# A bidirectional recurrence layer on 8 cores: state products moved behind the value projections, the first slot begun among the last jobs, one block prepared on another engine, output weights in other places

## The chip, the cores and the metric

The kernel runs on the 8 cores of one Trainium2 chip. Each core handles one half of the sequence of one batch element (4 elements, 2 halves), and no data pass between cores. The metric is the device time of the slowest core, in microseconds (us). Each core has TensorE (matrix products, here PE), VectorE (DVE), ScalarE (ACT), GpSimd (POOL) and SyncE (SP), each with a program of its own; they meet through semaphores. SP and POOL also start the transfers (DMA).

## What is computed

The reference, cut to its path for one layer:

```
h = rmsnorm(x, norm_w) * (1 + scale) + shift          # scale, shift, gate from silu(c) @ w_ada
p = h @ w_in                                          # 9 groups of 1024 columns
q, v, k_f, g_f, k_b, g_b = hgrn_prep(p)               # f = lb + (1 - lb) * sigmoid(z), k = 1 - f, g = log f
s_f, s_b = states of both directions after the 256 context tokens
o = scan_forward(q, k_f, v, g_f, s_f) + scan_backward(q, k_b, v, g_b, s_b)   # S_t = diag(f_t) S + k_t v_t^T
y_hg = o * rsqrt(mean(o^2)) * onorm_w * silu(gate_hg)
y_cv = bg * conv3(cg * h_cv) * silu(gate_cv)
y = concat(y_hg, y_cv) @ w_out
out = rmsnorm(x + gate * y, final_norm_w)
```

D is 1024, there are 8 heads of width 128 and 4096 tokens per sequence. A core owns 2048 tokens; of the other 2048 (the "pre" tokens) it needs only the state that they leave in one direction.

## The kernel before

**Stage P** computes the states with which the owned tokens start. Tokens come in blocks of 512: four pre blocks, the context (256 tokens), then the four own blocks, which are only normalised here. Each of these nine is a "preparation" p (0 to 8): load x into one of two tiles `xt`, squares (ACT, `squares`), their sum by a product with ones (PE, `ssq`), Ln and Exp for the reciprocal root (ACT, `rstds`), multiplication (DVE, `mult`), scale and shift (ACT, `affine`). The products of stage P are 48 **jobs** n, one per block and head. The first 24 and one in three of the rest are pre blocks; the rest are context jobs, forward (with values) and backward (`own` false, no values of their own). A job is: gate projection z (PE, L315), sigmoid (ACT, L394), forget factor (POOL `forget`, L533), running product (DVE `scan`), keys (DVE `keys`, L452), transposition of the keys (PE `keysT`, L283, then DVE `keys_copy`, L444), value projection (PE, L329), and the state product of keys and values (PE `outer`, L296). PE works in program order: z(n), outer(n-3), sums of squares, values(n), keysT(n-2). The tables `sq_jobs` and `ma_jobs` say in which job the squares and the multiplications and affines of each preparation lie; `rs_job` follows from the first. After the last job PE still runs outer(45), keysT(46), outer(46), keysT(47), outer(47), and DVE copies the four state banks to `Sst` (L512).

**Stage C** walks over 32 units (8 heads times 4 own blocks) in **slots** s. Slot s holds the projections of unit n = s (gate g, z0, z1, values v, queries q), the convolution of unit m = s-1 (gt, h, cg, bg), and the attention and output of unit t = s-4. A projection is 8 products of 128x512 (`proj`, L703) or 32 of 128x128 (`proj_v`, L710). All projections go round a ring of three PSUM banks, and PE waits until the reader of a bank's last content is done (`take_bank`, `freed_by`). Keys are transposed by DMA from SP's queue (`turn_F`, `turn_G`). The slots end with the output products (L830).

The last own block (preparation 8, block 0, first needed in slot 3) is made ready in stage C: its squares on ACT at the end of slot 0 (L864), its sums on PE in slot 1 (L698), Ln and Exp on ACT in slot 1, 8 multiplications and 4 affines on DVE at the end of slot 1 (L1083, L1087), 4 affines on ACT in slot 2 (L874). The branch gate is made piece by piece on DVE (L1095, `ga_slots` [3, 3, 3, 4, 5, 6, 7, 8]), from weights that SP loads, with one Silu of c on ACT in slot 2 (L924).

Every engine but PE starts stage C with `after_stageP`, which waits for all 48 state products and the four state copies. POOL loads the output weights in four groups of 4 rows (`load_wo`, L1224): group 0 in slot 29, groups 1, 2 and 3 in slots 30, 31 and 32, always behind `states_F` and ahead of the convolution's first tap `acc` (L1312). In slot 32 DVE's program begins with `taps(30)`, which reads that `acc`.

## Time and profile before

| what | us |
|---|---|
| times of three runs | 959.83, 960.0, 1100.55 |
| the profiled execution | 959.5 |
| span of its slowest core (core 2) | 958.5 |
| spans of the 8 cores | 951.9 to 958.5 |
| PE busy | 888.8 |
| DVE busy | 663.3 |
| ACT busy | 546.8 |
| POOL busy | 376.2 |

The third run above is one in which the chip ran disturbed; the others agree within 0.2 us. Some 1.0 us of the profiled execution lies outside its span. Stage P ends at about 249 us, stage C's slots run to about 828 us and the rest is the output.

### The profile page before, as it was taken

What the parts mean: (1) busy time and instruction counts of PE and PEld (TensorE: products, weight loads), DVE (VectorE), ACT (ScalarE), POOL (GpSimd) and SP (SyncE); (2) the same over time, 40 slices, a digit from 0 to 9 for tenths busy, and PEclk for the clock granted to TensorE, in tenths of its full rate; (3) what the DMA queues carried; (4) which work ended last, traced back from release to release, by engine and by line L of the source; (5) the groups of instructions that cost most, each with busy time, mean ns of one, the idle gap of its engine ahead of it and who ended that gap; (6) DMA issues with size and microseconds to landing.
All of it is one profiled execution on the core that took longest, in us unless ns stands there. A gap on an engine that the chain in (4) does not pass through costs nothing.

```text
span 958.5 us, 21927 instructions; the slowest of 8 cores (951.9 to 958.5 us)
## 1 busy us (share of the span) xinstructions
PE 888.8 (93%) x6548; PEld 514.7 (54%) x6548; DVE 663.3 (69%) x1266; ACT 546.8 (57%) x922; POOL 376.2 (39%) x564
## 2 busy tenths in 40 slices
PE   6888998987787999999999999999999999699996
PEld 3756666666443555555555555555555555344442
DVE  1657876777556788888777777878777777445433
ACT  4337777786466566665665666656666666222231
POOL 0213432233112444544545435445355364333432
PEclk9999999999999999999999999999999999999998
DMA  8898578430301225034033043142143134735432
GB/s 280 203 193 248 82 176 168 93 106 23 132 13 17 94 37 92 18 55 73 18 61 68 18 73 56 21 75 52 24 72 51 23 61 82 162 97 165 146 137 106
DMA packets 62853, 87.99 MB, mean 92 GB/s; under 512 B 37521, under 2 KB 37521, under 8 KB 61713
## 3 DMA queue, kind: packets, MB, share of 16 engines
q1 hardware_dynamic: 47922, 57.22, 21.0%
q0 software_dynamic: 14816, 29.36, 19.0%
q8 instruction: 57, 0.93, 0.4%
q14 instruction: 58, 0.48, 0.2%
HBM read 99.15 MB, written 8.39 MB: 112 GB/s over the span
## 4 chain that ended last, share of the span: by engine, by line
PE 74%; DMA 8%; issue 5%; DVE 5%; ACT 5%; POOL 1%; SPq 1%; DVEq 0%; ACTq 0%; POOLq 0%
PE pb L703 42%; PE pb L830 11%; PE pb L710 5%; PE pb L329 4%; DMA s_wzb<-w_ss 3%; PE pb L315 3%; DMA s_xt<-x_pre 2%; PE pb L740 1%; DVE s_xt L413 1%; DVE s_Ep L461 1%; DMA s_wpa<-w_pa 1%; DMA s_hT_own<-w_out 1%; PE pb L256 1%; ACT L354 1%; PE pb L296 1%
## 5 line engine op out<-in xcount | busy, mean ns | idle before, releaser
L703 PE MATMUL pb<-s_hT_own,s_wh 128*128 128x512 bf16 x1024 | 244.2, 383 | 4.4 <-ACT s_cgt L893 2.3
L703 PE MATMUL pb<-s_hT_own,s_wc 128*128 128x512 bf16 x1024 | 238.0, 381 | 7.1 <-ACT s_vh L930 4.5
L703 PEld LDWEIGHTS pb<-s_hT_own,s_wc 128*128 128x128 bf16 x1024 | 98.6, 98 | 117.9 <-issue 10.8
L703 PEld LDWEIGHTS pb<-s_hT_own,s_wh 128*128 128x128 bf16 x1024 | 98.3, 99 | 114.9 <-issue 10.3
L1267 POOL TENSOR_TENSOR s_ymixT<-s_acc,s_cgt 128x512 bf16<-128x512 f32 x32 | 40.7, 1272 | 224.9 <-DVE s_acc L1115 224.9
L533 POOL TENSOR_SCALAR s_fp<-s_sgp,s_noml 128x512 f32<-128x512 f32 (+1 forms) x48 | 47.7, 993 | 140.4 <-ACT s_sgp L394 130.5
L830 PE MATMUL pb<-s_hT_own,s_ymixT 128*128 128x512 bf16 x384 | 89.3, 382 | 3.5 <-DMA s_hT_own<-w_out 3.5
L903 ACT ACTIVATE s_sg<-pb 128x512 f32<-128x512 f32 x64 | 38.2, 597 | 89.4 <-PE pb L703 89.4
L893 ACT ACT_TABLE_LOAD x32 | 41.1, 1283 | 68.2 <-PE pb L703 68.2
L315 PE MATMUL pb<-s_hTp,s_wpa 128*128 128x512 bf16 x256 | 64.1, 393 | 4.6 <-DMA s_wpa<-w_pa 2.5
L329 PE MATMUL pb<-s_wpa,s_hTp 128*128 128x128 bf16 x1024 | 65.3, 224 | 2.9 <-DMA s_wpa<-w_pa 2.3
L1012 DVE SCALAR_TENSOR_TENSOR s_UG<-s_UG,s_rG,pb 128x128 f32<-128x128 f32 x120 | 41.6, 347 | 37.2 <-POOL s_SpG L1255 23.8
L329 PEld LDWEIGHTS pb<-s_wpa,s_hTp 128*128 128x128 bf16 x1024 | 61.8, 101 | 8.0 <-issue 4.7
L998 DVE SCALAR_TENSOR_TENSOR s_UF<-s_UF,s_rF,pb 128x128 f32<-128x128 f32 x120 | 41.6, 347 | 35.3 <-POOL s_SpF L1242 21.0
L1276 POOL TENSOR_SCALAR s_sg<-s_sg,s_nhoml,s_homl 128x512 f32<-128x512 f32 x64 | 49.6, 777 | 38.9 <-ACT s_sg L903 38.9
L830 PEld LDWEIGHTS pb<-s_hT_own,s_ymixT 128*128 128x128 bf16 x384 | 37.8, 99 | 50.1 <-issue 5.9
L710 PE MATMUL pb<-s_wh,s_hT_own 128*128 128x128 bf16 x1024 | 62.4, 219 | 0.0
L710 PEld LDWEIGHTS pb<-s_wh,s_hT_own 128*128 128x128 bf16 x1024 | 58.7, 98 | 0.9
L1312 POOL TENSOR_SCALAR s_acc<-s_u,s_convw 128x512 f32<-128x512 f32 x32 | 36.0, 1125 | 52.0 <-DVE s_u L1144 52.0
L1056 DVE TENSOR_TENSOR_SCAN s_BB<-s_scanmask,s_BB 128x260 f32<-128x260 bf16 x64 | 47.1, 736 | 10.0 <-ACT s_BB L911 9.8
L1057 DVE TENSOR_TENSOR_SCAN s_BB<-s_scanmask,s_BB 128x260 f32<-128x260 bf16 x64 | 50.8, 794 | 0.0
L1255 POOL TENSOR_SCALAR s_SpG<-s_UG,s_rG 128x128 bf16<-128x128 f32 x120 | 42.6, 371 | 16.9 <-DVE s_UG L1012 16.5
(174 smaller groups left out, 1660.5 us busy)
## 6 DMA issues: line engine op xcount, KB each, us to landing
s_wh<-w_hd POOLq DMA_DIRECT2D x8, 1280.0 KB, 11.6
s_xt<-x_pre SPq DMA_DIRECT2D x16, 512.0 KB, 9.5
s_wc<-w_cv POOLq DMA_DIRECT2D x8, 1024.0 KB, 10.0
s_xt<-x_own SPq DMA_DIRECT2D x16, 512.0 KB, 4.1
s_wc<-x_res SPq DMA_DIRECT2D x11, 512.0 KB, 3.8
out<-s_wc SPq DMA_DIRECT2D x11, 512.0 KB, 2.7
s_ymixT<-w_ga SPq DMA_DIRECT2D x8, 512.0 KB, 7.2
s_wpa<-w_pa POOLq DMA_DIRECT2D x7, 512.0 KB, 21.4
```

Of the source, the lines that this page charges most:

```text
L315: mm = e.matmul(pb[n % 2][:, 0:N], lhsT=wpa[:, h, 0, j, :] if d == 0 else wzb[:, h, j, :], rhs=hT[:, j, 0:N], start=(j == 0), stop=(j == K ...
L329: mm = e.matmul(pb[2][:, i * 128:(i + 1) * 128], lhsT=hT[:, j, i * 128:(i + 1) * 128], rhs=wpa[:, h, 1, j, :], start=(j == 0), stop=(j == ...
L533: e.tensor_scalar(out=fp[n % 2][:, f0:f0 + N], in0=sgp[n % 2][:, 0:N], scalar1=noml[:, d, h:h + 1], scalar2=1.0, op0=ALU.mult, op1=ALU.add ...
L703: mm = e.matmul(bank[:, :], lhsT=w[:, j, :], rhs=hT_own[:, b, j, :], start=(j == 0), stop=(j == KD - 1))
L710: mm = e.matmul(bank[:, x * 128:(x + 1) * 128], lhsT=hT_own[:, b, j, x * 128:(x + 1) * 128], rhs=w[:, 4, j, :], start=(j == 0), stop=(j == ...
L830: mm = e.matmul(bank[:, :], lhsT=ymixT[:, mi, i * 128:(i + 1) * 128], rhs=wo4[mi // 4][:, mi % 4, hf * HALF:(hf + 1) * HALF], start=(k == ...
L998: e.scalar_tensor_tensor(out=UF[:, v % 4, :], in0=cur, scalar=rF[n % 2][:, c % 4:c % 4 + 1], in1=PPF[:, (c % 4) * 128:(c % 4 + 1) * 128], ...
L1012: e.scalar_tensor_tensor(out=UG[:, v % 4, :], in0=cur, scalar=rG[hd % 2][:, c:c + 1], in1=PPG[:, (c % 4) * 128:(c % 4 + 1) * 128], op0=ALU ...
L1056: e.tensor_tensor_scan(out=X0, data0=scanmask[:, :], data1=X0, initial=0.0, op0=ALU.mult, op1=ALU.subtract).then_inc(S["v_sc2"], 1)
L1057: e.tensor_tensor_scan(out=X1, data0=scanmask[:, :], data1=X1, initial=0.0, op0=ALU.mult, op1=ALU.add).then_inc(S["v_sc2"], 1)
L1255: e.tensor_scalar(out=SpG[:, k, :], in0=cur, scalar1=rG[hd % 2][:, c:c + 1], scalar2=0.0, op0=ALU.mult, op1=ALU.add).then_inc(S["g_SG"], 1)
L1276: e.tensor_scalar(out=sg[:, k, :], in0=sg[:, k, :], scalar1=nhoml[:, d, hd:hd + 1], scalar2=homl[:, d, hd:hd + 1], op0=ALU.mult, op1=ALU.a ...
```

## The change

- In stage P `outer(n-3)` moves behind the value projection of job n. `outer` and `keysT` (now `keys_turned`) become functions that stage C can call too.
- The squares of preparation 1 move from jobs 2 and 3 to jobs 4 and 5, its multiplications and affines from jobs 5 and 6 to job 7, all 8 of each. Of preparation 2 the squares begin in job 8 in place of job 7. SP loads x of preparation 1 after the third head's weights have landed, in place of the second's.
- The last three state products and two transpositions of keys move into slot 0, behind g, z0 and z1. ACT, DVE, POOL and SP no longer wait for state products and copies ahead of stage C, only for the last z and value projections.
- The squares of preparation 8 are made by DVE in slot 0, ahead of its scans; the sums follow PE's last projection of slot 0; the multiplications and DVE's affines come at the end of slot 0, ACT's Ln and Exp late in slot 0 and its affines in slot 1. The Silu of c moves to slot 1, between two functions of the same table. `ga_slots` becomes [1, 2, 3, 4, 5, 6, 7, 8], SP's loads for it come one unit earlier.
- Output weights: group 1 lies in `wc[0]` and is loaded together with group 0 in slot 29, groups 2 and 3 in slots 30 and 31. Each load of POOL now also waits for `d_kG`, that the transposed keys of unit t = s-3 have landed. The residual tiles move to block 2 of `hT_own`; SP issues `turn_G(29)` ahead of the first two residual loads.

```diff
-        sq_jobs = {1: [2, 2, 2, 2, 3, 3, 3, 3], 2: [7, 7, 8, 8, 9, 9, 10, 10], ...
+        sq_jobs = {1: [4, 4, 4, 4, 5, 5, 5, 5], 2: [8, 8, 8, 9, 9, 9, 10, 10], ...
-        ma_jobs = {1: [5, 5, 5, 5, 6, 6, 6, 6], ...
+        ma_jobs = {1: [7, 7, 7, 7, 7, 7, 7, 7], ...
-            e.wait_ge(S["d_pa1"], 16)
+            e.wait_ge(S["d_pa2"], 16)
             load_x(1)
...
-                if n >= 3:
-                    outer(n - 3)
                 for p, j in at_job(sq_jobs, n - 1):
                     ssq(p, j)
                 if own:
...
+                if n >= 3:
+                    outer(e, n - 3)
                 if n >= 2:
-                    keysT(n - 2)
-            outer(NJ - 3)
-            keysT(NJ - 2)
-            outer(NJ - 2)
-            keysT(NJ - 1)
-            outer(NJ - 1)
+                    keys_turned(e, n - 2)
...
         def after_stageP(e):
-            e.wait_ge(S["p_P"], NJ)
-            e.wait_ge(S["v_S"], 4)
+            e.wait_ge(S["p_z"], NJ)
+            e.wait_ge(S["p_v"], NJP + NH)
...
+                    if n == 0:
+                        e.wait_ge(S["a_sg"], NJ - 1)
                     proj("g", n, w[:, 3], b)
+                    if n == 0:
+                        outer(e, NJ - 3)
+                        keys_turned(e, NJ - 2)
+                        e.wait_ge(S["a_sg"], NJ)
...
                     proj("z0", n, w[:, 1 + dF(hd)], b)
+                    if n == 0:
+                        outer(e, NJ - 2)
+                        keys_turned(e, NJ - 1)
+                        e.wait_ge(S["a_vt"], NJP + NH)
...
                     proj("z1", n, w[:, 2 - dF(hd)], b)
-                if s == 1:
-                    for j in range(KD):
-                        ssq(j)
+                    if n == 0:
+                        outer(e, NJ - 1)
...
                     proj("q", n, w[:, 0], b)
+                    if n == 0:
+                        for j in range(KD):
+                            ssq(j)
...
+            def squares0(j):
+                loaded(e, NPREP, j)
+                e.tensor_tensor(out=sq0[j], in0=x0[:, j, :], in1=x0[:, j, :], op=ALU.mult).then_inc(S["v_sq"], 1)
...
                     states_F(n - 1)
+                if n == 0:
+                    for j in range(KD):
+                        squares0(j)
                 if P1:
                     scans(n, 0)
...
                 if s == U1 - 3:
                     e.wait_ge(S["p_q"], U1 - 4)
+                    e.wait_ge(S["d_kG"], 16 * (s - 2))
                     load_wo(0)
-                if s >= U1 - 2:
+                    e.wait_ge(S["p_bg"], U1 - 4)
+                    load_wo(1)
+                if s in (U1 - 2, U1 - 1):
                     e.wait_ge(S["p_bg"], s - 1)
                     e.wait_ge(S["p_q"], s - 1)
-                    load_wo(s - U1 + 3)
+                    e.wait_ge(S["d_kG"], 16 * (s - 2))
+                    load_wo(s - U1 + 4)
                 if CV:
                     e.wait_ge(S["v_u"], m + 1)
```

## Rows read from the trace of the kernel before

**Rows 1.** Page: busy us of the engines, share of the span, instructions.
```profile
PE 888.8 (93%) x6548; PEld 514.7 (54%) x6548; DVE 663.3 (69%) x1266; ACT 546.8 (57%) x922; POOL 376.2 (39%) x564
```
**Rows 2.** Waits of PE, longest first: in total, times, longest (us).
```profile
PE pb L296 <- DVE s_kts L444: 15.3, 17, 2.2
```
**Rows 3.** PE's timeline, slots 1 to 4.
```profile
269.09 3.53 PE L703 MATMUL pb<-s_hT_own,s_wh 128*128 128x512 bf16 x8 [2.28 <-ACT s_cgt L893]
...
274.18 0.39 PE L729 MATMUL pb<-s_vh,s_ktF 128*128 128x128 bf16 x4
...
298.11 1.89 PE L703 MATMUL pb<-s_hT_own,s_wc 128*128 128x512 bf16 x8 [2.48 <-ACT s_u L917]
...
306.24 3.28 PE L703 MATMUL pb<-s_hT_own,s_wc 128*128 128x512 bf16 x8 [4.51 <-ACT s_vh L930]
...
336.69 0.22 PE L754 MATMUL pb<-s_am,s_vh 128*128 128x128 bf16 x1 [1.53 <-POOL s_SpF L1242]
```
**Rows 4.** Windows: us, busy of PE, PEld, DVE, ACT, POOL, PEclk, DMA share, GB/s.
```profile
300.00:310.00 10.00, 5.49 (x19) 2.03 (x17) 4.15 (x10) 7.51 (x12) 0.55 (x1) 0.83 0.26 14
```
**Rows 5.** PE's timeline, late jobs: start, us, instructions, [idle before <- releaser].
```profile
223.51 0.38 PE L296 MATMUL pb<-s_vt,s_kts 128*128 128x128 bf16 x4 [1.38 <-DVE s_kts L444]
...
231.08 0.27 PE L296 MATMUL pb<-s_vt,s_kts 128*128 128x128 bf16 x2 [1.06 <-DVE s_kts L444]
```
**Rows 6.** DVE's timeline between those two products.
```profile
227.53 1.27 DVE L461 TENSOR_TENSOR_SCAN s_Ep<-s_fp,s_carry,s_ones 128x512 f32<-128x512 f32 x1
...
230.45 0.28 DVE L444 COPY s_kts<-pb 128x256 bf16<-128x256 bf16 x1
```
**Rows 7.** ACT's timeline: squares, gt's Silu, a table load for the Silu of c.
```profile
262.68 4.25 ACT L864 ACTIVATE s_ymixT<-s_xt 128x512 bf16<-128x512 f32 x8
...
268.34 0.60 ACT L893 ACTIVATE s_cgt<-pb 128x512 f32<-128x512 f32 x1
...
300.80 1.28 ACT L924 ACT_TABLE_LOAD   x1
```
**Rows 8.** ACT's timeline, early jobs: the second four affines of preparation 1.
```profile
84.63 3.03 ACT L369 ACTIVATE s_hTp<-s_xt,s_modsb,s_gvec 128x512 bf16<-128x512 f32 x4
```
**Rows 9.** PE's timeline: the last state products and slot 0.
```profile
246.28 0.27 PE L296 MATMUL pb<-s_vt,s_kts 128*128 128x128 bf16 x2 [2.18 <-DVE s_kts L444]
...
249.38 6.60 PE L703 MATMUL pb<-s_hT_own,s_wh 128*128 128x512 bf16 x24 [0.29 <-issue]
```
**Rows 10.** DVE's timeline: state copies, slot 0's first scan, multiplications, affines.
```profile
249.19 2.48 DVE L512 COPY s_Sst<-pb 128x512 f32<-128x512 f32 x4 [0.73 <-PE pb L296]
...
258.72 0.70 DVE L1056 TENSOR_TENSOR_SCAN s_BB<-s_scanmask,s_BB 128x260 f32<-128x260 bf16 x1 [5.79 <-ACT s_BB L911]
...
284.57 4.89 DVE L1083 TENSOR_TENSOR s_xt<-s_xt,s_rs 128x512 f32<-128x512 f32 x8
289.39 1.91 DVE L1087 TENSOR_SCALAR s_hT_own<-s_xt,s_gvec,s_modsb 128x512 bf16<-128x512 f32 x4
```
**Rows 11.** POOL's timeline, slots 31 and 32.
```profile
807.85 0.81 POOL L1224 DMA_DIRECT2D s_hT_own<-w_out  x1
...
825.42 0.70 POOL L1312 TENSOR_SCALAR s_acc<-s_u,s_convw 128x512 f32<-128x512 f32 x1
```
**Rows 12.** PE's timeline around the start of the output.
```profile
824.64 0.22 PE L754 MATMUL pb<-s_am,s_vh 128*128 128x128 bf16 x1 [1.44 <-POOL s_SpF L1242]
...
834.35 1.24 PE L830 MATMUL pb<-s_hT_own,s_ymixT 128*128 128x512 bf16 x5 [3.47 <-DMA s_hT_own<-w_out]
```
**Rows 13.** Page, DMA issues: transpositions for G (last: median us to landing).
```profile
s_ktG<-s_kh SPq DMA_TRANSPOSE x32, 2.5
```
**Rows 14.** DVE's timeline: the first tap of slot 32.
```profile
816.01 0.73 DVE L1112 SCALAR_TENSOR_TENSOR s_acc<-s_u,s_convw,s_acc 128x504 f32<-128x504 f32 x1
```
**Rows 15.** Chain that ended last, its longest pieces: start, us, what.
```profile
813.68 4.28 DMA s_ktG<-s_kh
```
**Rows 16.** Core 0: PE's last product of the first output tile.
```profile
836.88 0.38 PE L830 MATMUL pb<-s_hT_own,s_ymixT 128*128 128x512 bf16 x1 [0.73 <-POOL s_ymixT L1261]
```

More of the change, by code:

```diff
@@ L248, in stageP_sp, with keys_turned, outer @@
                 load_x(p)
+        def keys_turned(e, n):
+            h, d, hT, N, k, own = jobs[n]
+            tb = pb[3][:, :].bitcast(BF16)
+            e.wait_ge(S["v_kh"], n + 1)
+            if n > 0:
+                e.wait_ge(S["v_kt"], n)
+            for i in range(N // 128):
+                tr = e.transpose(out=tb[:, i * 128:(i + 1) * 128], in_=khat[n % 3][:, i * 128:(i + 1) * 128], identity=ident_b[:])
+            tr.then_inc(S["p_kT"], 1)
+        def outer(e, n):
+            h, d, hT, N, k, own = jobs[n]
+            e.wait_ge(S["v_kt"], n + 1)
+            e.wait_ge(S["a_vt"], vidx(n) + 1)
+            if d == 1 and h == 4:
+                e.wait_ge(S["a_ln"], NPREP)
+            bank = pb[(4 if d == 0 else 6) + h // 4]
+            for i in range(N // 128):
+                opens = i == 0 and h % 4 == 0 and (d == 1 or k == 0)
+                closes = i == N // 128 - 1 and k == NBP and h % 4 == 3
+                mm = e.matmul(bank[:, (h % 4) * 128:(h % 4 + 1) * 128], lhsT=kts[n % 2][:, i, :], rhs=vt[vidx(n) % 3][:, i, :],
+                              start=opens, stop=closes)
+            mm.then_inc(S["p_P"], 1)
         def stageP_pe(e):
@@ L274, in stageP_pe @@
                 ada(i)
-            def keysT(n):
-                h, d, hT, N, k, own = jobs[n]
-                tb = pb[3][:, :].bitcast(BF16)
-                e.wait_ge(S["v_kh"], n + 1)
-                if n > 0:
-                    e.wait_ge(S["v_kt"], n)
-                for i in range(N // 128):
-                    tr = e.transpose(out=tb[:, i * 128:(i + 1) * 128], in_=khat[n % 3][:, i * 128:(i + 1) * 128], identity=ident_b[:])
-                tr.then_inc(S["p_kT"], 1)
-            def outer(n):
-                h, d, hT, N, k, own = jobs[n]
-                e.wait_ge(S["v_kt"], n + 1)
-                e.wait_ge(S["a_vt"], vidx(n) + 1)
-                if d == 1 and h == 4:
-                    e.wait_ge(S["a_ln"], NPREP)
-                bank = pb[(4 if d == 0 else 6) + h // 4]
-                for i in range(N // 128):
-                    opens = i == 0 and h % 4 == 0 and (d == 1 or k == 0)
-                    closes = i == N // 128 - 1 and k == NBP and h % 4 == 3
-                    mm = e.matmul(bank[:, (h % 4) * 128:(h % 4 + 1) * 128], lhsT=kts[n % 2][:, i, :], rhs=vt[vidx(n) % 3][:, i, :],
-                                  start=opens, stop=closes)
-                mm.then_inc(S["p_P"], 1)
             for n in range(NJ):
@@ L663, in take_bank @@
             return PRJ[r % 3]
-        wog = [wh[0][:, 0:4 * D]] + [hT_own[:, b, :, :].rearrange("p j t -> p (j t)") for b in range(3)]
+        wog = [wh[0][:, 0:4 * D], wc[0][:, 0:4 * D]] + [hT_own[:, b, :, :].rearrange("p j t -> p (j t)") for b in range(2)]
+        hT2s = hT_own[:, 2, :, :].rearrange("p j t -> p (j t)")
         wo4 = [w.rearrange("p (m d) -> p m d", m=4) for w in wog]
@@ L898, in stageC_act @@
                     e.activation(out=ymixT[:, hd, b * 512:(b + 1) * 512], in_=bank_of("g", n)[:, :], func=AF.Silu).then_inc(S["a_sgg"], 1)
+                    if n == 1:
+                        e.wait_ge(S["d_cb"], 16)
+                        e.activation(out=silu_c, in_=silu_c, func=AF.Silu).then_inc(S["a_si"], 1)
                     for k in range(2):
@@ L919, in stageC_act @@
                     squares(t)
-                if s == 2:
+                if s == 1:
                     for j in range(0, KD, 2):
                         affine0(j)
-                    e.wait_ge(S["d_cb"], 16)
-                    e.activation(out=silu_c, in_=silu_c, func=AF.Silu).then_inc(S["a_si"], 1)
                 if P1:
@@ L932, in stageC_act @@
                     exps(n, 1)
+                    if n == 0:
+                        rstd0()
                 if t >= 0:
                     rstd_heads(t)
-                if s == 0:
-                    for j in range(KD):
-                        squares0(j)
-                if s == 1:
-                    rstd0()
                 if P1:
@@ L1152, in stageC_dve @@
                     queries(n)
-                if s == 1:
+                if s == 0:
                     for j in range(KD):
@@ L1359, in load_x @@
                 elif p < 2:
-                    e.wait_ge(S["p_bg"], U1 - 4)
+                    e.wait_ge(S["p_bg"], U1 - 1)
+                    e.wait_ge(S["p_q"], U1 - 1)
                 else:
@@ L1365, in stageC_sp @@
             for n in range(U1):
-                if n == 3:
+                if n == 2:
                     prepared(e, NPREP, KD - 2)
```

21 lines of the change are left out of this document (8 added, 13 removed).

## The prediction, made before the change was run

> **What bounds the kernel.** I read the page's busy times first, then PE's waits, then PE's timeline from end to end, and for each gap there the timeline of the engine named in it. PE is busy 888.8 of 958.5 us [rows 1], and from about 340 to 816 us its timeline has no gap at all: a slot there is 17.4 us of products back to back. So only PE's gaps and its slow stretches can be won, some 70 us, in three places: the start and the jobs (to 249 us), slots 0 to 4 (249 to 337 us), and the turn to the output (816 to 835 us). The largest entry of the waits is a job's state product waiting for DVE's copy of the keys, 15.3 us in 17 pieces [rows 2]; the others that the change touches come once or twice each. A second cost stands beside a gap: after 4.51 us of idling 8 products took 3.28 us where they normally take 1.89 [rows 3]. The granted clock, 0.83 over the 10 us from 300 [rows 4], is a mixture of its two levels, 1.2 and 2.4 GHz.
>
> **The jobs.** Of the 15.3 us, 3.6 (2.18 + 0.72 + 0.72) lie behind the last job and are counted with slot 0. That leaves 11.7 us in 14 waits. With the values (1.8 us) ahead of the state product, a wait in a job with values looks gone. I don't book it, because of what is late next. Take the pair of [rows 5]. The wait of 1.38 at 223.51 goes, and PE is 1.4 us early. But the product at 231.08 belongs to a backward job, which has no values to put ahead. It waits for the copy at 230.45, which DVE reaches through scan, keys and a multiplication back to back from 227.53 [rows 6], and that chain hangs on ScalarE's Ln, Exp and two table loads, not on PE. So the second wait grows by what the first gave. The same holds at 119 and 124 us: job 16 needs affines whose multiplications DVE reaches at the same time as before. Following all 14 in this way I keep 0.7 us; the ends are 0 and 8.5 us, the sum of the waits in jobs with values.
>
> **Preparation 1, moved back.** Up to 81 us weights and x arrive at the pace of a full DMA; the reordering lets the fourth head's weights come some 2 us sooner, but later weights gate the next jobs. Then the 8 multiplications and 8 affines stand together in job 7, ahead of job 8, whose first products need them. From the end of job 6's values (about 79 to 80 us): copy 0.6, table load 1.28 [rows 7], Ln and Exp 1.3, table load 1.28, sigmoid 0.6, copy of values 0.6 (behind the values of job 7, 84.7), then 8 affines at 0.73 (twice the 3.03 of [rows 8], less overlap) gives 90 to 93 us for the last, and job 8's projection ends there, against 91.3 before. I take 1.0 us lost, with ends of 0.8 won and 2.4 lost.
>
> **Slot 0 begun early.** Before, PE reaches g at 249.38 after three waits [rows 9]. Now g can run at 243.6, z0 at 246, z1 at 248.1; the last state product ends at 250.2, 1.2 us later than before, and slot 0's q ends at 253.6. The gain does not reach the next slot at once. DVE makes four state copies (2.48, [rows 10]) after that product, 0.3 for two small factors, then 8 squares. A square is a product of 128x512 f32, and the nearest row is the 8 multiplications at 4.89 [rows 10]: 250.35 + 2.48 + 0.3 + 4.89 = 258.0. Only then come the scans, which before began at 258.72. So PE idles about 4.5 us behind q, feeding sums, and gt(0) starts near 258.2 in place of 259.33. The 8 squares leave ScalarE (4.25, [rows 7]): Silu of gt(0) moves from 268.34 to about 264.9 (scans 0.7 us earlier, 4.25 of squares less, 1.2 of Ln and Exp more). z1(1) waits for that and for z0(1), so it starts at 266.1 in place of 269.09, at full clock (1.6 us), with the sums of 1.7 us gone from behind it. The state product that follows is at 274.18 before [rows 3] and 267.9 now: **6.3 us won**.
>
> Costed at nothing: the mults and affines, 4.89 + 1.91 on DVE [rows 10], now run from 264.2 to 271.0, hidden by PE's slot 1 with 0.3 us to spare before q(1) needs a bank that DVE frees at 274.8. Without that cover they cost one for one.
>
> At this place a rule speaks against the change. POOL's first tap took 0.70 us alone [rows 11] and 1.4 us in most other slots, beside DVE work. The Trainium skill (SBUF — State Buffer, "SBUF: two separate sides") states that a VectorE instruction with two inputs in SBUF and a GpSimd instruction reading SBUF exclude each other for their full length. The squares have two such inputs and POOL's two key gates fall among them; by that rule the scans would start up to 1.5 us later (an estimate, twice a gate's 0.76) and the win be 4.8 us. The row of 8 multiplications had no POOL work beside it, so it does not decide.
>
> **Slots 2 to 4.** Before, the multiplications and affines of block 0 in slots 1 and 2, and the Silu of c with its table loads (300.80, [rows 7]), make PE wait 2.48 and 4.51 us, and the slow stretch after it costs 1.4 + 0.3 [rows 3]. All of this work now sits a slot earlier or between functions of one table. In slot 2 I find one new wait, g(2) for the branch gate, 0.2 us. **8.5 us won.** In slot 3 the three gate pieces become one (1.3 us each, DVE), which takes away the 1.53 us of slot 4 [rows 3]: **1.5 us won**. The pieces in slots 1 and 2 fall where DVE is idle for 4 us until PE's next state product. SP's four loads, one unit earlier, stand ahead of a transposition that is due 15 us later.
>
> **The output's start.** Group 3 of the weights came last: 3.47 us of waiting at 834.35 [rows 12]. It is now requested some 8 us sooner and that wait goes. But the request stands on POOL ahead of `acc(30)`, and now waits for the transposition of unit t = 28, which needs slot 31's keys. Before, POOL requested group 2 at 807.85 [rows 11] and did `acc` at 809.87. Now it holds from 807.9 until the transposition (issued 813.68) lands. Behind it: request 0.81, `acc` 0.70, then DVE's taps, POOL's convolution and gate products, both state chains, and PE's product at 824.64 [rows 12]. With a landing after 2.5 us (the page's median, [rows 13]) the taps start at 818.2 in place of 816.01 [rows 14]: 2.2 us later, and the whole chain with it. With the 4.28 us that its own chain shows [rows 15] it is 4.0. I take the first, since nothing else is under way then. The Trainium skill (DMA: Bandwidth & Descriptors, "Issuing engines are not separate DMA queues") states that transfers of all issuers interleave on the same 16 engines; before, group 2 was under way beside this transposition, and by that rule the 4.28 would be the price of it. The rows agree, 4.28 beside a median of 2.5. What PE gets: on core 0 (span 958.4), with no wait for weights, the first output tile already ends on POOL's gate product [rows 16], so the whole 2.2 is lost there; on core 2 the 3.47 and a slow stretch of 1.7 go, the chain's 2.2 and a slow stretch before the output come: 0.8 lost. I take **1.7 lost**; the ends are 3 us lost and 2 won.
>
> **Sum** against the profiled execution's 959.5 us (span 958.5 and 1.0 around it, 0.5 below the median of 960.0): -0.7 + 1.0 - 6.3 - 8.5 - 1.5 + 1.7 = -14.3, so 945.2; I say 945.
>
> **Rivals.**
> 1. The forecast, 942 to 949: 0.57.
> 2. The jobs' waits really go: if the backward jobs' waits don't grow (their copy being early enough once PE leads), all 8.5 us of waits in jobs with values are won in place of 0.7, and if POOL's hold is hidden the 1.7 as well: 945.2 - 7.8 - 1.7 = 936; with half of it 940. For it: 14 waits that all name the copy. Against: [rows 6], DVE back to back. 0.18.
> 3. Slot 0 gives nothing: DVE is the chain through slot 0, and squares blocked by POOL, or copies behind a later last product, put the scans 2 to 3 us later, the multiplications lose their 0.3 us of cover, and slot 1 waits again. Then the 6.3 shrinks to about 1: 950.5, and up to 954 with the late ends of preparation 1 and the output. For it: DVE has no gap there from 249 to 271 us. 0.21.
> 4. Slower: the clock. PE idles 4.5 us behind q with only sums trickling in, then pauses again at g(1) and z0(1). If the low level held through slots 1 and 2 (31.6 us of products, which then take twice as long) the price were 31.6 us and the time 977; it decides from 14.3 us of products at the low level. Against: after every gap of before the products were back at their usual 0.22 us within some 3.5 us [rows 3]. 0.04.
> That the change doesn't do what it says is part of 3: "begun among the last jobs" moves g by 5.8 us but gt(0) by 1.
>
> **From cases to numbers.** About 2% (19 us, below 940.8 or above 979) is what a measurement of this kernel tells from no change. Below 940.8 lies most of rival 2 and little else: 0.18. Above 979: 0.02. The range runs from 937 to 953: it takes in half of rival 2 and most of rival 3.
>
> **What would show it.** PE: g at about 243.6, gt(0) near 258.2 after a gap of 4 to 5 us, the first state product of slot 1 near 268; no wait over 1 us at slots 2 to 4, slot 4 beginning near 308.6 (323.75 before). Jobs: waits for the copy fewer, but those of backward jobs longer, with PE at job 46 within 1 us of before. Output: POOL idle for some 8 us in slot 31, taps 2 us later against gt(31), no wait for weights, PE waiting 3 to 5 us for SpF. I would be wrong if backward jobs don't wait longer, if scans of slot 0 start past 260, or if a new wait shows in the steady slots.

## The result, and the profile after

| | before | after |
|---|---|---|
| median of 6 runs each, us | 960.0 | 955.8 |
| profiled execution, us | 959.5 | 957.6 |
| its span, slowest core | 958.5 (core 2) | 956.5 (core 3) |
| spans of the 8 cores | 951.9 to 958.5 | 942.8 to 956.5 |

The ratio is 0.9954, with an interval of 0.9940 to 0.9968: some 4.4 us faster, where 14.3 were forecast. The time lies above the forecast's range. Ratios and intervals here and below use undisturbed runs alone. The profiled execution of the changed kernel is the slowest of its six (954.0 to 957.6), so its slowest core shows a smaller gain than the medians.

The page's busy times of the changed kernel, answering [rows 1], and then PE's waits on its slowest core, answering [rows 2]:

```profile
PE 895.0 (94%) x6548; PEld 518.7 (54%) x6548; DVE 668.1 (70%) x1274; ACT 539.8 (56%) x912; POOL 377.4 (39%) x564
```
```profile
PE pb L280 <- ACT s_sqx L342: 8.4, 3, 4.3
PE pb L270 <- DVE s_kts L439: 8.0, 7, 2.0
PE pb L315 <- DMA s_wpa<-w_pa: 6.9, 5, 3.2
PE pb L315 <- ACT s_hTp L364: 6.3, 5, 2.4
PE pb L747 <- POOL s_SpF L1248: 5.4, 1, 5.4
PE pb L722 <- DMA s_ktF<-s_kh: 3.2, 1, 3.2
```

The waits for the copies of the keys fell from 15.3 to 8.0 us. What is new, or longer, are waits for weights and for affines in the early jobs, one for the transposition `ktF`, and a longer one for SpF. PE's busy time rose by 6.2 us although it has the same 6548 products. Time at the lower clock is part of that (1.6, 1.0 and 2.8 us in the places shown below); the rest was not followed.

**Where the time went.** PE's timeline was cut at marks that both kernels have, on each of the eight cores. "Keys 6" is the transposition of the keys of job 6 (PE does it in job 8), F0, F5, F28 are the state products of units 0, 5 and 28. In the changed kernel keys 47 stand in slot 0, behind g and z0.

| stretch of PE, us | before, mean of 8 | after, mean of 8 | change | slowest cores, 2 before and 3 after |
|---|---|---|---|---|
| start to keys 6 | 91.8 | 94.6 | +2.8 | 93.7 to 98.4, +4.7 |
| keys 6 to keys 47 | 154.1 | 155.0 | +0.9 | +0.9 |
| keys 47 to F0 | 26.7 | 20.3 | -6.4 | -6.4 |
| F0 to F5 | 93.7 | 84.1 | -9.6 | -9.3 |
| F5 to F28 | 402.1 | 402.7 | +0.6 | +0.5 |
| F28 to the last product | 177.8 | 182.7 | +4.9 | 179.1 to 186.9, +7.8 |
| last product at | 946.3 | 939.3 | -7.0 | 949.0 to 947.1, -1.9 |

The last mark that stands in the same place in both kernels is keys 45, inside the last job. From keys 6 to it the mean core takes 150.2 us before and 150.4 after, from it to F0 30.6 and 24.9: slot 0 and the last state products together win 5.7 us.

So the mean core gained 7 us and the slowest 2. Keys 6 were already uneven (88.4 to 95.0 before, 91.1 to 98.4 after); what became uneven is the last stretch (177.4 to 179.1 before, 180.6 to 186.9 after), and the four cores that are latest at the start lose most there: core 3 has 98.4 and 186.9, core 6 has 91.6 and 180.6. The metric is the slowest core.

**The start.** PE's timeline on core 3, jobs 6 and 8; then ScalarE's before job 8; then the window of the slow stretch (us, busy of PE, PEld, DVE, ACT, POOL, granted clock, DMA share, GB/s).

```profile
77.07 3.52 PE L315 MATMUL pb<-s_hTp,s_wpa 128*128 128x512 bf16 x8 [3.21 <-DMA s_wpa<-w_pa]
...
90.02 0.38 PE L315 MATMUL pb<-s_hTp,s_wpa 128*128 128x512 bf16 x1 [2.38 <-ACT s_hTp L364]
90.72 4.81 PE L315 MATMUL pb<-s_hTp,s_wpa 128*128 128x512 bf16 x7 [0.32 <-ACT s_hTp L364]
95.33 2.97 PE L327 MATMUL pb<-s_wpa,s_hTp 128*128 128x128 bf16 x32
```
```profile
83.55 0.60 ACT L397 ACTIVATE s_vt<-pb 128x512 bf16<-128x512 f32 x1 [2.11 <-PE pb L270]
84.17 1.28 ACT L349 ACT_TABLE_LOAD   x1
...
86.80 1.28 ACT L389 ACT_TABLE_LOAD   x1
...
89.07 5.74 ACT L364 ACTIVATE s_hTp<-s_xt,s_modsb,s_gvec 128x512 bf16<-128x512 f32 x8
```
```profile
90.00:98.00 8.00, 6.94 (x38) 3.59 (x39) 5.57 (x8) 6.96 (x11) 1.90 (x4) 0.57 0.67 163
```

Job 8's first product waits 2.4 us for an affine, and the next seven stand in step with the affines: 4.81 us for 7 is 0.69 each, and 5.74 for 8 affines is 0.72. The clock is then at its lower level, 1.2 GHz (granted 0.57 of full in the window), so that the 32 products of the values take 2.97 us where they take 1.95 otherwise, as the 8 products at 77.07 took 3.52 in place of 1.89.

The wait for an affine ahead of job 8 is there on all eight cores, 1.3 us on four and 2.4 on four. In the mean PE begins job 6 at 74.3 us, 2.9 sooner than before, and ends the gate projection of job 8 at 91.7, 2.2 later: from the one to the other it takes 17.4 us where it took 12.3.

**Slots 0 and 1.** PE, then VectorE and POOL, core 3, answering [rows 3, 9, 10].

```profile
249.09 1.89 PE L696 MATMUL pb<-s_hT_own,s_wh 128*128 128x512 bf16 x8 [0.21 <-ACT s_sgp L389]
...
256.96 1.89 PE L696 MATMUL pb<-s_hT_own,s_wh 128*128 128x512 bf16 x8
...
264.41 3.31 PE L696 MATMUL pb<-s_hT_own,s_wc 128*128 128x512 bf16 x8 [0.17 <-issue]
267.52 5.92 PE L696 MATMUL pb<-s_hT_own,s_wh 128*128 128x512 bf16 x24
273.27 0.39 PE L722 MATMUL pb<-s_vh,s_ktF 128*128 128x128 bf16 x4
```
```profile
255.44 2.48 DVE L507 COPY s_Sst<-pb 128x512 f32<-128x512 f32 x4 [1.48 <-PE pb L270]
...
257.99 5.73 DVE L1086 TENSOR_TENSOR s_ymixT<-s_xt 128x512 bf16<-128x512 f32 x8
263.64 0.69 DVE L1055 TENSOR_TENSOR_SCAN s_BB<-s_scanmask,s_BB 128x260 f32<-128x260 bf16 x1
```
```profile
258.32 4.25 POOL L1282 TENSOR_SCALAR s_sg<-s_sg,s_nhoml,s_homl 128x512 f32<-128x512 f32 x2 [7.00 <-DVE s_nhoml L980]
```

The last of slot 0's five projections (q) starts at 256.96 and ends at about 258.8, the eight sums trickle in behind the squares, and gt(0) starts at 264.41 at the low clock. From there PE has no wait up to F0. Up to slot 5 two short waits follow, 0.33 and 0.55 us; the 2.48, 4.51 and 1.53 of [rows 3] are gone.

**Slot 30.** PE at F29 and the same products one slot later; POOL's two requests; SP's transposition, and one in slot 31 used below; the loads from 755 to 790 us (KB each, us to landing); the landings of `ktF` from 740 to 800 us; the window; core 3.

```profile
780.93 0.58 PE L722 MATMUL pb<-s_vh,s_ktF 128*128 128x128 bf16 x4 [3.18 <-DMA s_ktF<-s_kh]
781.31 6.41 PE L696 MATMUL pb<-s_hT_own,s_wc 128*128 128x512 bf16 x16
...
801.48 3.62 PE L696 MATMUL pb<-s_hT_own,s_wc 128*128 128x512 bf16 x16
```
```profile
763.39 0.81 POOL L1230 DMA_DIRECT2D s_wh<-w_out  x1
764.21 0.75 POOL L1230 DMA_DIRECT2D s_wc<-w_out  x1
```
```profile
768.17 1.30 SPq L1357 DMA_TRANSPOSE s_ktF<-s_kh  x1
...
813.58 1.17 SPq L1363 DMA_TRANSPOSE s_ktG<-s_kh  x1
```
```profile
s_wh<-w_out POOLq DMA_DIRECT2D x1, 1024.0 KB, 11.4
s_wc<-w_out POOLq DMA_DIRECT2D x1, 1024.0 KB, 16.4
```
```profile
DMA to landing us min/median/max: 2.4/3.4/12.4
```
```profile
778.00:788.00 10.00, 7.07 (x28) 3.10 (x29) 2.88 (x8) 3.53 (x5) 3.03 (x6) 0.66 0.54 84
```

Groups 0 and 1 of the output's weights, 1 MB each, are requested at 763.39 and 764.21, and the transposition, issued at 768.17, lands 12.4 us later. PE waits 3.2 us, then 16 products take 6.41 us where they take 3.62: 2.8 more at the low clock. Other cores wait between nothing and 3.5 us.

The rows show more than that the two are slow together. Group 1 lands at 764.21 + 16.4 = 780.6, the transposition at 768.17 + 12.4 = 780.6. On all eight cores `ktF` of this slot takes 8.8 to 12.7 us and lands within 0.4 us of group 1. The same holds behind a single load: the `ktG` issued at 813.58, 0.3 us behind the request for group 3 (813.29, 10.7 us to landing), takes 10.6 us and lands 0.2 us behind it; PE doesn't need it until about 838.6. So what counts is how much of the loads is still to come when the transposition is issued.

**The output's start.** POOL, VectorE's first tap and PE, core 3, answering [rows 11, 12, 14, 16]; the last fence is the slot's gt product on core 2 of the kernel before.

```profile
813.29 0.81 POOL L1230 DMA_DIRECT2D s_hT_own<-w_out  x1 [8.80 <-DMA s_ktG<-s_kh]
```
```profile
814.95 0.74 DVE L1115 SCALAR_TENSOR_TENSOR s_acc<-s_u,s_convw,s_acc 128x504 f32<-128x504 f32 x1 [2.26 <-POOL s_acc L1322]
```
```profile
811.06 1.89 PE L696 MATMUL pb<-s_hT_own,s_wc 128*128 128x512 bf16 x8
...
823.60 0.27 PE L747 MATMUL pb<-s_am,s_vh 128*128 128x128 bf16 x1 [5.38 <-POOL s_SpF L1248]
...
834.96 0.38 PE L835 MATMUL pb<-s_wc,s_ymixT 128*128 128x512 bf16 x1 [0.73 <-POOL s_ymixT L1267]
```
```profile
814.47 1.89 PE L703 MATMUL pb<-s_hT_own,s_wc 128*128 128x512 bf16 x8
```

From gt to the first tap it was 816.01 - 814.47 = 1.54 us, and is 814.95 - 811.06 = 3.89: the chain is 2.35 later. From gt to the output product of the heads it was 10.17 and is 12.54, 2.4 later. No wait for weights is left.

### The profile page after: what moved, and what is told of

It is laid out like the page before. It is cut to its first block, busy times and chain, and to the rows that moved or that the text cites. A ratio compares the mean times of both kernels' runs of the same rounds, so it can differ in the third digit from the quotient of the medians.

```text
span 956.5 us, 21929 instructions; the slowest of 8 cores (942.8 to 956.5 us)
## 1 busy us (share of the span) xinstructions
PE 895.0 (94%) x6548; PEld 518.7 (54%) x6548; DVE 668.1 (70%) x1274; ACT 539.8 (56%) x912; POOL 377.4 (39%) x564
## 4 chain that ended last, share of the span: by engine, by line
PE 72%; DMA 8%; DVE 6%; issue 5%; ACT 4%; POOL 2%; SPq 1%; DVEq 0%; ACTq 0%; POOLq 0%
PE pb L696 41%; PE pb L835 11%; PE pb L703 5%; PE pb L315 4%; DMA s_wpa<-w_pa 4%; PE pb L327 3%; DMA s_wzb<-w_ss 3%; DVE s_Ep L456 1%; PE pb L733 1%; DMA s_ktF<-s_kh 1%; DVE s_xt L408 1%; POOL s_fp L528 1%; PE pb L747 1%; PE pb L722 1%; PE pb L750 1%
## 5 line engine op out<-in xcount | busy, mean ns | idle before, releaser
L696 PE MATMUL pb<-s_hT_own,s_wc 128*128 128x512 bf16 x1024 | 242.6, 386 | 0.8 <-ACT s_vh L932 0.3
L696 PE MATMUL pb<-s_hT_own,s_wh 128*128 128x512 bf16 x1024 | 241.4, 380 | 0.9 <-DVE s_cgt L1110 0.6
L528 POOL TENSOR_SCALAR s_fp<-s_sgp,s_noml 128x512 f32<-128x512 f32 (+1 forms) x48 | 43.8, 914 | 147.1 <-ACT s_sgp L389 136.7
L315 PE MATMUL pb<-s_hTp,s_wpa 128*128 128x512 bf16 x256 | 66.6, 399 | 14.1 <-DMA s_wpa<-w_pa 6.9
L327 PE MATMUL pb<-s_wpa,s_hTp 128*128 128x128 bf16 x1024 | 67.7, 229 | 2.6 <-DMA s_wpa<-w_pa 2.2
L327 PEld LDWEIGHTS pb<-s_wpa,s_hTp 128*128 128x128 bf16 x1024 | 64.7, 103 | 9.9 <-issue 3.8
L1282 POOL TENSOR_SCALAR s_sg<-s_sg,s_nhoml,s_homl 128x512 f32<-128x512 f32 x64 | 54.4, 851 | 38.9 <-ACT s_sg L907 31.9
L835 PE MATMUL pb<-s_hT_own,s_ymixT 128*128 128x512 bf16 x256 | 60.6, 379 | 0.1
L1248 POOL TENSOR_SCALAR s_SpF<-s_UF,s_rF 128x128 bf16<-128x128 f32 x120 | 47.2, 407 | 5.3 <-DVE s_UF L997 4.5
```

The source lines that it names most:

```text
L315: mm = e.matmul(pb[n % 2][:, 0:N], lhsT=wpa[:, h, 0, j, :] if d == 0 else wzb[:, h, j, :], rhs=hT[:, j, 0:N], start=(j == 0), stop=(j == K ...
L327: mm = e.matmul(pb[2][:, i * 128:(i + 1) * 128], lhsT=hT[:, j, i * 128:(i + 1) * 128], rhs=wpa[:, h, 1, j, :], start=(j == 0), stop=(j == ...
L528: e.tensor_scalar(out=fp[n % 2][:, f0:f0 + N], in0=sgp[n % 2][:, 0:N], scalar1=noml[:, d, h:h + 1], scalar2=1.0, op0=ALU.mult, op1=ALU.add ...
L696: mm = e.matmul(bank[:, :], lhsT=w[:, j, :], rhs=hT_own[:, b, j, :], start=(j == 0), stop=(j == KD - 1))
L835: mm = e.matmul(bank[:, :], lhsT=ymixT[:, mi, i * 128:(i + 1) * 128], rhs=wo4[mi // 4][:, mi % 4, hf * HALF:(hf + 1) * HALF], start=(k == ...
L1248: e.tensor_scalar(out=SpF[:, c, :], in0=cur, scalar1=rF[n % 2][:, c % 4:c % 4 + 1], scalar2=0.0, op0=ALU.mult, op1=ALU.add).then_inc(S["g_ ...
```

## The experiments

Twelve runs, four to a chip, each beside the kernel before on that chip. Three repair one loss each, one joins them, and the other eight, one a repetition, ask what the parts are worth.

| run | median us | ratio to before | interval |
|---|---|---|---|
| the change | 955.8 | 0.9954 | 0.9940 to 0.9968 |
| early_back | 950.9 | 0.9900 | 0.9883 to 0.9916 |
| spread | 950.9 | 0.9905 | 0.9890 to 0.9920 |
| nohold | 952.1 | 0.9919 | 0.9904 to 0.9933 |
| all3 | 943.8 | 0.9823 | 0.9808 to 0.9837 |
| all3_again | 942.8 | 0.9817 | 0.9803 to 0.9832 |
| valfirst | 960.0 | 0.9990 | 0.9980 to 1.0000 |
| late0 | 944.5 | 0.9838 | 0.9825 to 0.9852 |
| prep8_back | 955.0 | 0.9946 | 0.9933 to 0.9960 |
| mid | 945.4 | 0.9852 | 0.9835 to 0.9869 |
| sums_later | 943.5 | 0.9826 | 0.9811 to 0.9840 |
| states_first | 946.6 | 0.9849 | 0.9833 to 0.9866 |
| gates_wait | 945.8 | 0.9842 | 0.9827 to 0.9857 |

**early_back.** On the changed kernel:
```diff
-        sq_jobs = {1: [4, 4, 4, 4, 5, 5, 5, 5], 2: [8, 8, 8, 9, 9, 9, 10, 10], ...
+        sq_jobs = {1: [2, 2, 2, 2, 3, 3, 3, 3], 2: [7, 7, 8, 8, 9, 9, 10, 10], ...
-        ma_jobs = {1: [7, 7, 7, 7, 7, 7, 7, 7], ...
+        ma_jobs = {1: [5, 5, 5, 5, 6, 6, 6, 6], ...
-            e.wait_ge(S["d_pa2"], 16)
+            e.wait_ge(S["d_pa1"], 16)
             load_x(1)
```


> The changed kernel with preparation 1 (its squares, sums, multiplications, affines) and the request for its x put back to the jobs and the point of the kernel before; preparation 2's squares too. Theory (the start gave back what the slots won): over the eight cores the state products of job 6 began 4.0 us later in the changed kernel than before, behind waits for affines ahead of job 8; those waits go, the transposed keys of job 6 come back to 84-95 us, and the time falls by some 4.3 us from 955.8 to about 951.5. Rival (the start is set by the arrival of weights and x, whatever the jobs do): the wait for squares of x, 2.3 us near 62-65 us, comes back in place of the waits at job 8, and the time stays at 955-956.

Measured 950.9. (The 4.0 us of the expectation do not come out: the state products of job 6, which the change also puts behind the values, begin 5.3 us later in the mean, keys 6 2.8.) Keys 6 come at 90.1 in the mean and at 92.8 at the latest, where it was 94.6 and 98.4. The wait for squares does come back, 2.05 us at 64.28 on core 7, and job 8 starts without a wait:

```profile
64.28 1.10 PE L280 MATMUL pb<-s_sqx,s_ones_b 128*128 128x512 bf16 x2 [2.05 <-ACT s_sqx L342]
...
87.41 1.89 PE L315 MATMUL pb<-s_hTp,s_wpa 128*128 128x512 bf16 x8
```
The theory holds: the new place of preparation 1, with the later request of its x, costs 5 us. Job 8's gate projection ends at 87.8 in the mean, where it was 91.7.

**spread.** On the changed kernel, for POOL:
```diff
+                if s == U1 - 4:
+                    e.wait_ge(S["p_q"], U1 - 4)
+                    load_wo(0)
                 if s == U1 - 3:
-                    e.wait_ge(S["p_q"], U1 - 4)
-                    e.wait_ge(S["d_kG"], 16 * (s - 2))
-                    load_wo(0)
                     e.wait_ge(S["p_bg"], U1 - 4)
                     load_wo(1)
```


> The changed kernel with group 0 of the output's weights requested in slot 28 and group 1 alone in slot 29, where the changed kernel requests both in slot 29; groups 2 and 3 as in the changed kernel. Theory (two loads of 1 MB in one slot delay the transposition of ktF): the wait of 3.2 to 3.5 us for ktF in slot 30 goes, slots 29 to 31 take 48.0 us on every core in place of 48 to 54, and the time is 952 to 953 in place of 955.8. Rival (any weights under way delay it, the pair is not the cause): the wait comes back in slot 29, 30 or 31 on some core and the time stays within 1 us of 955.8.

Measured 950.9, 4.9 us less, more than expected. F29 has no wait on any core, the last stretch takes 180.1 to 180.6 on all of them, and `ktF` lands within 4.4 us on core 0 and within 6.3 on the others. (The edit also leaves out group 0's wait for `d_kG`; in the changed kernel POOL's request at 763.39 followed its work without a pause, so that wait had cost nothing.) PE at F29 and the landings from 740 to 800 us, core 0:

```profile
777.30 0.39 PE L722 MATMUL pb<-s_vh,s_ktF 128*128 128x128 bf16 x4
```
```profile
DMA to landing us min/median/max: 3.7/4.3/4.4
```
In slots 28 to 30 `ktF` is issued 4.8 us behind one load of 1 MB that takes 7.8 to 10.7, and lands 0.4 to 0.6 us behind it, early enough for PE; behind two loads it lands too late.

**nohold.** On the changed kernel:
```diff
                 if s in (U1 - 2, U1 - 1):
                     e.wait_ge(S["p_bg"], s - 1)
                     e.wait_ge(S["p_q"], s - 1)
-                    e.wait_ge(S["d_kG"], 16 * (s - 2))
                     load_wo(s - U1 + 4)
```


> The changed kernel with POOL's request for group 3 of the output's weights no longer waiting for the transposition of unit 28 in slot 31; it stays where it is, in the same order. Theory (the hold moved the chain of the last slot): the stretch from the last forward state product to the last product, 132.7 us in the changed kernel on every core and 129.7 before, falls to 129.7 to 131, and the time is 953 to 954 in place of 955.8. Rival (the transposition beside a weight load is what is slow, 4.28 in place of 2.5 us, or the weights come late again): the stretch stays at 132 or more and the time at 955 to 956.

Measured 952.1, 3.7 us less, also more than expected. POOL requests group 3 without a wait, and `acc` follows 2 us behind; PE's gt, the first tap and the heads' product, core 4:

```profile
802.11 0.81 POOL L1230 DMA_DIRECT2D s_hT_own<-w_out  x1
804.12 1.37 POOL L1321 TENSOR_SCALAR s_acc<-s_u,s_convw 128x512 f32<-128x512 f32 x1 [1.21 <-DVE s_u L1150]
```
```profile
808.73 1.89 PE L696 MATMUL pb<-s_hT_own,s_wc 128*128 128x512 bf16 x8
...
818.91 0.22 PE L747 MATMUL pb<-s_am,s_vh 128*128 128x128 bf16 x1 [2.89 <-POOL s_SpF L1248]
```
```profile
810.27 0.73 DVE L1115 SCALAR_TENSOR_TENSOR s_acc<-s_u,s_convw,s_acc 128x504 f32<-128x504 f32 x1
```
The tap is back at 1.54 us behind gt (810.27), the heads' product at 10.18. Both distances are those of the kernel before to 0.01 us, so what the chain had lost was the hold. From F31 to the last product it is 126.7 to 130.4 us, as the theory has it or less. (The form without the wait also drops it for group 2, one slot earlier; it was long satisfied there.)

**all3**, the three edits together.

> The three edits together: start as in the kernel before, one load of output weights a slot from slot 28 on, no hold in slot 31. Theory (three separate losses add up): 955.8 - 4.3 - 3.0 - 2.3 = 946.2, near the 945 that was forecast for the change. Rival (the losses lie on different cores, so that the slowest core loses only one or two of them): 949 to 951.

Measured 943.8, and 942.8 when repeated. By the ratios the parts are worth 5.2, 4.7 and 3.4 us, 13.3 in sum, and together 12.6. The spans of the cores lie within 6 us of each other again (936.4 to 942.0). This version beats both kernels.

> The kernel with the three repairs once more, beside the next three on one chip: 943 to 945 by every theory; it measures what a repetition differs by.

**valfirst**, one part of the change alone, on the kernel before:
```diff
-                if n >= 3:
-                    outer(n - 3)
                 for p, j in at_job(sq_jobs, n - 1):
 ...
+                if n >= 3:
+                    outer(n - 3)
                 if n >= 2:
                     keysT(n - 2)
```


> The kernel before with one part of the change alone: in each job the values stand ahead of the state product of three jobs earlier. Theory (my forecast for this part: the backward jobs' waits for DVE's copy grow by what the others lose): the stretch from the transposed keys of job 6 to those of job 47, 154 us on most cores, shortens by 0.7 and the time is 959.8 beside 960.5. Rival (the waits really go): 8.5 us less, 952.

Measured 960.0 beside 960.4. The second case of my forecast, 8.5 us won, is out. But the stretches say more than the time: keys 6 come 2.1 us sooner (89.7; the six other runs with the same early jobs and the values first have 90.1 to 91.0), keys 6 to 47 take 154.4 (0.3 more), and 1.1 and 0.4 us are lost from there to F0 and F5. Why these are lost was not followed. The waits, in the mean of the eight cores, show what became of those for the copy of the keys. Up to keys 6 they fall from 2.2 to 0.4 us, and that is won. From keys 6 to keys 45 they fall from 10.6 to 7.8, the three that grow (of jobs 27, 33 and 39) by 2.0 in all; but waits for affines grow from 0.3 to 2.1 and those for squares from 3.6 to 4.2, and the stretch stays as long (150.2 and 150.6).

**states_first**, the same part taken out of all3.

> The three repairs, with the state product of three jobs earlier back in its place ahead of the sums and the values in every job. Theory (the order in the jobs is worth under a microsecond in either direction, DVE's chain being the same): within 1 us of the three repairs, from transposed keys of job 6 to those of job 47 153 to 155 us. Rival (values first wins in this kernel, where PE is not held at job 8): 3 us or more slower.

Measured 946.6 beside 942.8 on the same chip: 3.8 us slower. My theory (within 1 us) fell. Keys 6 come at 92.5 in place of 90.5, and keys 6 to 47 take 155.1 in place of 154.1. Over all runs with preparation 1 in its old place, keys 6 come at 92.2 with the state product first (2 runs) and at 90.4 with the values first (7 runs). So this part is worth 1.8 us in the first jobs. In the changed kernel itself job 8's wait for affines stands behind them; that it takes back what they win there was not tested by a run of its own.

**late0**, all3 with the last state products ahead of slot 0:
```diff
                     proj("g", n, w[:, 3], b)
-                    if n == 0:
-                        outer(e, NJ - 3)
-                        keys_turned(e, NJ - 2)
 ... (and the two further places; all five calls stand behind the last job again)
```


> The kernel with all three repairs (943.8), and the last three state products and two key transpositions put back ahead of slot 0, as in the kernel before; the squares of preparation 8 stay on VectorE in slot 0. Theory (the early start of slot 0 is worth nothing, since PE's five products of slot 0 end before the eight sums can, with or without it): the transposed keys of job 47 come at the same time and the first state product of slot 1 follows 20 to 20.5 us behind, time 943.5 to 944.5. Rival (the start of g 5.8 us earlier is what won): 2 to 5.8 us lost, 946 to 949.6.

**prep8_back**, all3 with preparation 8 on ScalarE and in slots 0 to 2 as before:
```diff
+                if s == 0:
+                    for j in range(KD):
+                        squares0(j)
+                if s == 1:
+                    rstd0()
-                if n == 0:
-                    for j in range(KD):
-                        squares0(j)
 ... (sums, multiplications, affines, Silu of c, gate pieces and SP's wait likewise)
```


> The kernel with all three repairs (943.8), and preparation 8, the Silu of c and the gate pieces put back where the kernel before has them (squares on ScalarE at the end of slot 0, sums and multiplications in slot 1, affines in slots 1 and 2); slot 0 still begins among the last jobs. Theory (the whole gain of slots 0 to 5 hangs on the preparation, none on the early start): first state product of slot 1 some 26 us behind the transposed keys of job 47, slots 1 to 5 in 93.6 us in place of 84, time 958 to 960. Rival (the early start earns the 5 us of slot 0 by itself): 953 to 955.

Measured 944.5 and 955.0. From keys 6 to F0 the means are 180.8 before, 176.0 in late0, 177.4 in prep8_back, and 175.2 and 174.5 in the two runs of all3. So preparation 8 in its new places wins 4.8 us alone, the early start 3.4 alone, and both together 5.6 to 6.3: they stand in for each other. Against valfirst (182.2), which has the same order in the jobs, it is 6.2, 4.8 and 7.0 to 7.7, and the same conclusion. The time of late0 is at the edge of the theory's, but its stretch from keys 47 to F0, 22.1 us, is not the 20 to 20.5 expected, and prep8_back is 3 us under the theory's time, with 22.2 in place of 26. The 955.0 of prep8_back is also the end of its rival's 953 to 955. That the early start is worth nothing is refuted; beside the other part it is worth about 1 us of the stretch, and 1.4 to 2.0 us by the ratios, whose intervals touch. PE on core 1 of late0:

```profile
250.09 8.09 PE L704 MATMUL pb<-s_hT_own,s_wh 128*128 128x512 bf16 x24 [0.32 <-issue]
...
261.53 1.89 PE L699 MATMUL pb<-s_ymixT,s_ones_b 128*128 128x512 bf16 x8
```
and on core 4 of prep8_back:
```profile
253.08 1.89 PE L696 MATMUL pb<-s_hT_own,s_wc 128*128 128x512 bf16 x8
258.75 5.24 PE L696 MATMUL pb<-s_hT_own,s_wh 128*128 128x512 bf16 x16 [3.78 <-ACT s_vh L935]
...
265.95 1.89 PE L696 MATMUL pb<-s_hT_own,s_wh 128*128 128x512 bf16 x8 [1.96 <-ACT s_cgt L898]
```
In late0 PE is busy from g to F0 but for 0.25 us, at the low clock for part of the first 24 products, and the squares hide behind it; in prep8_back PE is early and waits for ScalarE. F0 to F5 takes 93.9 us in prep8_back and 84.3 in late0, so that gain hangs on what prep8_back puts back, preparation 8 with the Silu of c and the gate pieces, and not on the early start. Which of the three gives how much was not tested.

**mid** and **sums_later**, all3 with preparation 1 elsewhere (squares in jobs 3 and 4, multiplications and affines in job 6; x requested behind head 2's weights in mid, behind head 1's in sums_later):

> The kernel with all three repairs (943.8), with preparation 1 halfway between the two kernels: x requested behind the weights of head 2, squares in jobs 3 and 4, multiplications and affines in job 6. Theory (in the kernel before PE waits 1.9 to 2.3 us for squares of an x that lands late, in the changed kernel for affines ahead of job 8; halfway neither wait is there): 1 to 2 us won, 942 to 943. Rival (the weights of heads 5 to 7 land when they land): 943.8, unchanged, with waits for weights in jobs 5 to 7; and if the affines are late for job 8 again, 945 to 948.

> The three repairs, x of preparation 1 requested as early as before (behind the weights of head 1), and its squares in jobs 3 and 4, multiplications and affines in job 6. Theory (the loss of the halfway version was the later request of x, not the jobs): the waits for squares, 1.9 and 0.6 us in jobs 2 and 3, go, and no wait for affines comes; 1 to 2 us faster than the three repairs. Rival (weights of the next heads take the place of that wait, PE being ahead of its data until about 81 us): no difference, within 0.7 us.

mid took 945.4, 1.6 us more than all3 where 1 to 2 less were expected: the squares still wait for x, 2.02 us at 76.04 on core 4. sums_later took 943.5, 0.7 us from the repetition: the rival holds, PE is ahead of its data there and each wait is replaced by the next. So a later place of the sums costs nothing that shows; a later request of x seems to cost 2 us, but the intervals of mid and sums_later touch.

**gates_wait**, all3 with one wait added for POOL:
```diff
                 if P1:
+                    if n == 0:
+                        e.wait_ge(S["v_sq"], KD)
                     key_gates(n)
```


> The three repairs, and in slot 0 POOL's two key gates wait until VectorE has done the 8 squares. Theory (VectorE's two-input products and POOL's gates hold each other up): the squares take 4.89 us in place of 5.72, each gate 0.77 in place of 2.1; but the gates end at about 5.3 + 1.6 us behind the first square where they ended 4.6 us behind it, so scans begin some 1 to 2 us later and the time is 1 to 2 us longer. Rival (the squares are slow for another reason, their output in another tile): squares still 5.7 us, gates 0.77, scans 2 us later.

VectorE and POOL, core 0:
```profile
246.44 4.89 DVE L1086 TENSOR_TENSOR s_ymixT<-s_xt 128x512 bf16<-128x512 f32 x8
254.51 0.70 DVE L1055 TENSOR_TENSOR_SCAN s_BB<-s_scanmask,s_BB 128x260 f32<-128x260 bf16 x1 [3.18 <-ACT s_BB L915]
```
```profile
251.63 1.52 POOL L1282 TENSOR_SCALAR s_sg<-s_sg,s_nhoml,s_homl 128x512 f32<-128x512 f32 x2 [11.95 <-DVE s_ymixT L1086]
```
The squares take 4.89 in place of 5.72 and two gates 1.52 in place of 4.25, as the theory has it. The scans start 8.07 us behind the first square where it was 5.65, F0 follows keys 47 by 22.9 in place of 20.4, and the time is 3.0 us longer, more than the 1 to 2 expected: the scans also wait 3.18 us for ScalarE's Ln, which follows the gates. The rival, another tile as the cause of slow squares, is out.

## Why the prediction was wrong, step by step

- **Slot 0: right.** 6.3 us forecast; from keys 47 it is 6.4, from keys 45, the mark that did not move, 5.7. The gap behind q was forecast at about 4.5 us and is 5.6; of the difference 0.84 is that the 8 squares were put at 4.89 and take 5.73. The runs add that either of the two parts would have earned most of it alone.
- **The rule on the shared port** was given 1.5 us at worst. The Trainium skill (SBUF — State Buffer, "SBUF: two separate sides") has such instructions of the two engines exclude each other. The trace agrees in kind: the squares lose 0.83, the two gates 2.7; in size VectorE lost about half of what I had worked out from the rule, and the 4.8 us that it gave for the slot did not come out.
- **Slots 2 to 4: right.** 8.5 + 1.5 forecast, 9.6 measured in the mean.
- **Preparation 1, moved back: the first failed step.** Forecast +1.0, with ends of -0.8 and +2.4; measured +2.8 in the mean, +4.7 between the slowest cores, and 5 by the run that undoes it. I worked the chain from job 6's values at 79 to 80 us to a last affine at 90 to 93, and set it against job 8's 91.3 before, all for one core. The durations in the chain were right, and so is its end in the mean of the cores, 91.7. But before, that mean is 89.5 (core 2, which I had read, is a late one), and on core 3 the weights let PE into job 6 at 77.07 only, after 3.2 us of waiting, so the chain of table loads began at 84.17 and its last affine ended at 94.8. No term stood for the low clock either, 1.6 us behind one wait and 1.0 behind the other.
- **The jobs: near in the time, right in part in the reason.** -0.7 forecast; from keys 6 it is +0.9 to keys 47 and +0.2 to keys 45. Waits for the copy did grow in later jobs, by 2.0 us, but most of the 2.8 us by which they still fell went to longer waits for affines and squares, which I had named for job 16 alone. And about 1.8 us of waits in the first eight jobs are really won; in the changed kernel job 8's wait stands behind them.
- **The homes of the weights: the second failed step, put at nothing.** I costed the order of group 3 and not that groups 0 and 1 now go out together in slot 29. A transposition issued 4 us behind 2 MB of loads landed late for PE: 186.9 us in the last stretch on core 3 and 180.6 to 185.8 on the others, where spread takes 180.1 to 180.6. The Trainium skill (DMA: Bandwidth & Descriptors, "Issuing engines are not separate DMA queues") says that transfers of all issuers interleave on the same engines. The 12.4 us in slot 29 agree with it. I had applied it to slot 31 alone, for the 4.28 us beside group 2; on the other seven cores of the kernel before that same transposition took 2.6 to 3.0. The prediction also gave a new wait in the steady slots as a sign that it is wrong: this is one.
- **The hold of POOL: right for the chain.** 2.2 us later forecast for taps and chain, 2.35 measured. Net I took +1.7; from gt of slot 31 to the last product it is +1.5 between the two slowest cores ((947.1 - 811.06) - (949.0 - 814.47)). On the other cores, which had no wait for weights to lose, it is more: the last stretch is 177.7 us on most cores before, 180.4 in spread and 177.5 in all3.
- **The steady slots:** 0.6 us longer, where nothing was forecast; 0.4 of it lies between F9 and F10, in slot 10, where PE does the gate's two products. Why was not followed.
- **The metric.** The sum was made for one core. The changed kernel's cores differ by 13.7 us where they differed by 6.6: the wait in slot 30 is 1.7 to 3.5 us on the four cores that are latest already and 0.9 or less on the others, and the clock behind it adds to it. That turns a mean gain of 7 us into 2 between the profiled spans; between the medians it is 4.2.
- **The sum again**, between the slowest cores, forecast in brackets: start +4.7 (+1.0), jobs +0.9 (-0.7), slot 0 -6.4 (-6.3), slots 1 to 4 -9.3 (-10.0), steady slots +0.5 (0), end +7.8 (+1.7). Of the 12.5 us between -14.3 and -1.8, 6.1 are in the last stretch and 3.7 at the start.

Of the rivals none is what happened. The third comes nearest in size (950.5 to 954), but by a loss in slot 0, where the win came as forecast; the second is refuted by valfirst.

## What to carry to other kernels

When an edit renames buffers, write down for each transfer what else is under way from then on, and look at what small transfer the matrix engine will need within the next ten microseconds: behind two loads of 1 MB a transposition that takes 2.4 us with nothing else under way took 12.4, because it landed with the last of them. Work a chain that hangs on arrivals for the latest core, not for one core, and add behind each wait the products that run at the low clock. Undo an edit's parts one by one before judging it: here three parts of the change took 13 of the 17 us that the others had won.
